# Two accumulators for the depthwise convolution, gate units moved into the channel stage, and weights fetched one stage ahead

## The chip, the cores and the metric

The kernel runs on all 8 cores of one Trainium2 chip. The metric is the device time of the slowest core in microseconds (us), and the time given for a kernel is the median of its runs.

## What is computed

One layer of a hybrid encoder over two sequences (1024 and 2048 positions, 1024 channels), all in fp32: RMSNorm, one wide input projection, a state-space branch (depthwise convolution of five taps over x, B and C, silu, chunked scans in both directions, a silu gate, RMSNorm), a branch of attention in dilated windows (rotated q and k, three window patterns, a silu gate), one output projection, a residual and a last RMSNorm.

```python
h = rms_norm(x, norm_in)
q, k, v, z_attn, z_ssd, xbc, dt_f, dt_b = split(h @ w_in)
xbc = silu(conv5(xbc, conv_w) + conv_b)            # x, B and C
y_ssd = rms_norm((scan_fwd + scan_bwd + d_skip * x) * silu(z_ssd), norm_ssd)
y_attn = dilated_mixture(rotary(q), rotary(k), v) * silu(z_attn)
y = rms_norm(x + concat(y_ssd, y_attn) @ w_out, norm_f)
```

## The kernel before, in words

Each core owns 416 positions (slots) of one sequence and, with halos, walks all the positions that its outputs need: five segments, four of 416 columns and one of 384. Channels lie on the partitions. A fp32 product is made of three passes of eight matmuls (`product`, lines 116 to 121): weights and activations are split into a high and a low part, and high times high, low times high and high times low are summed in PSUM. ACT casts the high part of a weight (line 159), GpSimd (POOL) subtracts for the low part (line 163), and a ring of two raw buffers is fed by SP (`WeightRing`, lines 133 to 164).

Five stages follow each other, each a block with all engines meeting at its end.

The channel stage (`channel_phase`) projects dt, B, x, C and the state-space gate zs. The order of units is a string; each unit has one group (zs, C) or five (B, x), and every engine walks the same numbers. A group's product lands in one of two PSUM banks (chan_out) and ACT takes it: a plain copy into u for a convolution (lines 391 and 394), a silu into zs (line 381). When a unit's five pieces are in u, VectorE (DVE) convolves the whole row of 2096 columns in `convolve`: halo pieces (lines 564 to 567; 557 and 558 for C), the first tap with the bias (line 578, TENSOR_SCALAR), then four accumulating taps (line 582, SCALAR_TENSOR_TENSOR), all into the one tile acc. ACT applies silu to acc (line 399) at the number two after the unit's end, where the end is the last group plus a lag given by a table. SP stores the core's own columns. For x, TensorE (PE) then turns the pieces into positions on partitions (`turn`, line 685, tile tr with two buffers), VectorE multiplies each turned piece with its decay (`weigh`, line 595, into xw), TensorE adds up the states (`add_state`, line 700) and VectorE combines them (`combine`, lines 605 and 609). Which group these chores follow stands in a short plan per kind, as the numbers after the unit's end:

```python
plan = {"x": ((3, "turn", 0), (3, "turn", 1), (4, "turn", 2), (4, "turn", 3), (4, "state", 1), (4, "state", 2),
              (5, "turn", 4), (5, "state", 3), (6, "state", 4)),
```

On VectorE the order is weigh (this unit), convolve (the next unit), combine (this unit). The units stand in this order:

```python
order = "dt0 B0 zs0 zs1 zs2 zs3 zs4 zs5 x0 zs6 x1 x2 x3 B1 x4 x5 x6 x7 zs7 C0 C1"
```

The value stage (`value_phase`) multiplies all positions with four quarters of the value weights, with the chunked scans between. Its SP code fetches a quarter in four pieces of 256 KB (line 840), and the first quarter goes out between the loads of B, C, rows and entries (lines 877 to 884). ACT casts (line 959), TensorE multiplies (line 1110).

The key stage (`key_phase`) does, for each of eight pairs of heads, q (one group), k (five groups) and za (one group, the gate of attention); in the last pair k, q, za. A q or k group is rotated by a chain: ACT copies it out plain (line 1334), SP starts four DMAs that swap its halves (line 1247), VectorE multiplies by cos (1347) and sin (1349) and adds (1355), ACT reorders it, SP stores it in its natural order and as k_by or q_by. The gate takes silu on ACT (line 1326) and a store (line 1283). Two raw weights are fetched when the stage begins (line 150).

The window stage does the attention of each pair (its first product stands on line 1506), the output stage the last projection.

Of the kernel before, what the change touches and what calls it, by code (L numbers as in the profile page):

```python
# [22 lines left out]
P = 128  # L23
D = 1024
# [108 lines left out]
class WeightRing:  # L133


    def __init__(self, nc, mem, t_in, units):
        self.nc, self.t_in, self.units = nc, t_in, units
        self.raw = [mem.sbuf(f"w_raw{i}", [P, KT, P]) for i in range(2)]
        self.hi = [mem.sbuf(f"w_hi{i}", [P, KT, P], F32R) for i in range(2)]
        self.lo = [mem.sbuf(f"w_lo{i}", [P, KT, P], F32R) for i in range(2)]  # L140
        self.w_in = mem.ring("w_in", 2)
        self.w_high, self.w_low = mem.sems("w_high", "w_low")
# [24 lines left out]
def channel_phase(nc, c, t_in, h_hi, h_lo, keep, scratch):  # L167
# [3 lines left out]
    first = {"dt": None, "B": W_B, "x": W_X, "C": W_C, "zs": W_ZS}  # L171

    order = "dt0 B0 zs0 zs1 zs2 zs3 zs4 zs5 x0 zs6 x1 x2 x3 B1 x4 x5 x6 x7 zs7 C0 C1"

    lag = {("B", 0): 9, ("B", 1): 1, ("x", 4): 1, ("x", 0): 2, ("x", 1): 1, ("x", 2): 1, ("x", 3): 1, ("x", 7): 1, ("C", 0): 2, ("C", 1): 2}
    units = [Unit(name[:-1], int(name[-1]), None if name == "dt0" else first[name[:-1]] + int(name[-1])) for name in order.split()]
    groups, convs = [], []
    for n, unit in enumerate(units):
        unit.number = n
        cuts = {"C": [own_with_halo], "zs": [segment(0)]}.get(unit.kind, [segment(g) for g in range(SEGS)])  # L180
# [30 lines left out]
    with ExitStack() as stack:  # L211
# [3 lines left out]
        u_t = [mem.sbuf(f"u{i}", [P, U_W]) for i in range(2)]  # L215
        acc = mem.sbuf("acc", [P, CONV_W])
# [17 lines left out]
        dt_in, dt_folded, dt_steps, dt_act, sums_ready, rows_turned, rows_out = mem.sems(  # L234
            "dt_in", "dt_folded", "dt_steps", "dt_act", "sums_ready", "rows_turned", "rows_out")


        dt_chan = acc[0:2 * DTW, 0:SLOTS]
# [25 lines left out]
        ident_in, mats_in, tables_in = mem.sems("ident_in", "mats_in", "tables_in")  # L264
# [31 lines left out]

        def channel_of(unit):
# [6 lines left out]
        def _(sp):  # L304
            for t in range(NTILES):
# [8 lines left out]
                if t == 3:  # L314
                    sp.dma_start(dt_raw[:, :, :], t_in["w_dt"]).then_inc(dt_w_in, 16)
                    weights.fetch(sp, 0)
                if t == 11:
                    weights.fetch(sp, 1)
                    sp.dma_start(c["mats"][:, P:CONST_W], t_in["mats"][:, P:CONST_W]).then_inc(mats_in, 16)
            for name in ("params", "flags", "side"):  # L320
                sp.dma_start(c[name][:, :], t_in[name]).then_inc(tables_in, 16)
            sp.dma_start(bias[:, :], t_in["dt_bias"].to_broadcast([Q, DTW])).then_inc(dt_in, 16)
            sp.dma_start(rate[:, :], t_in["a_log"].to_broadcast([Q, DTW])).then_inc(dt_in, 16)
            stored_zs = 0

            def store_conv(unit):
# [4 lines left out]
                sp.dma_start(at[first:first + P, :], acc[:, 0:OWN]).then_inc(own_stored, 16)  # L331

            for number in numbers:
                unit, g, cut = groups[number] if number < len(groups) else (None, None, None)
                if g == 0 and unit.number >= 1:
                    weights.fetch(sp, unit.number + 1)
                if number == dt_end + 10:
# [11 lines left out]
                if unit and unit.kind == "zs":  # L349
                    sp.wait_ge(taken, number + 1)  # L350
                    sp.dma_start(scratch["zs"][unit.j * P:(unit.j + 1) * P, :], zs[unit.j % 2][:, :]
# [5 lines left out]
            for i in range(2):  # L357
                sp.wait_ge(zs_stored[i], 16 * PAIRS // 2)

        @block.gpsimd  # L360
        def _(pool):
            for i in range(2):
                nc.gpsimd.memset(u_t[i][:, (SEGS - 1) * SEG_W + SEG_LEN[-1] + 2 * HALO:U_W], 0.0).then_inc(zeroed, 1)
            pool.wait_ge(dt_w_high, 1)
# [6 lines left out]
        def _(act):  # L371
            def take(number):
# [5 lines left out]
                elif unit.kind == "zs":  # L378

                    act.wait_ge(zs_stored[unit.j % 2], 16 * (unit.j // 2))  # L380
                    nc.scalar.activation(zs[unit.j % 2][:, :], bank[:, 0:OWN], ACT.Silu).then_inc(taken, 1)
                else:
                    if g == 0 and unit.conv == 1:

                        act.wait_ge(dt_steps, dt_free)
                    if g == 0 and unit.conv >= 2:

                        act.wait_ge(convolved, unit.conv - 1)
                    u = u_t[unit.conv % 2]
                    if unit.kind == "C":  # L390
                        nc.scalar.copy(u[:, 0:SEG_W], bank[:, 0:SEG_W]).then_inc(taken, 1)
                    else:
                        at = g * SEG_W + HALO
# [1642 lines left out]
```

## Time and profile before

| | us |
|---|---|
| median of 3 runs | 1246.22 (1242.78 to 1316.41) |
| the profiled execution's own time | 1243.05 |
| its span on the slowest core | 1240.9 (cores 1223.3 to 1240.9) |
| busy: TensorE, VectorE, ACT, POOL | 1121.2, 650.4, 455.9, 215.3 |

The span goes from the first to the last instruction of the slowest core in the profiled execution; the own time holds what lies around it as well. Stages by the timeline: channel to 424, value to 678, key to 951, then windows and output. PE is TensorE, DVE VectorE, POOL GpSimd, SP the engine that starts the transfers. A row of a timeline gives the start, the duration, the engine, the line and the tiles; several equal instructions in a row are drawn together, and in brackets stands the engine's idle time before it and what ended it.

### The profile page before, as it was taken

How to read it: one execution, taken by the hardware profiler on the slowest of the kernel's cores; microseconds unless marked ns; L12 is line 12 of the kernel's file. 1: busy time of each engine (PE TensorE's matmuls, PEld its weight loads, DVE VectorE, ACT ScalarE, POOL GpSimd, SP SyncE). 2: the span in 40 equal slices, each digit the busy share in tenths (PEclk: the TensorE clock that was granted, in tenths of full speed). 3: DMA queues.
4: the chain of work that ended last, by engine and by line, in shares of the span. 5: the costliest groups of instructions: out<-in, count | busy, mean ns of one | idle time of the engine just before them, and what ended most of it. 6: DMA issues, size and time to landing. Idle time of an engine off the chain costs nothing. (4 is left out here: it accounts for less than half of the span.)

```text
span 1240.9 us, 20784 instructions; the slowest of 8 cores (1223.3 to 1240.9 us)
## 1 busy us (share of the span) xinstructions
PE 1121.2 (90%) x8454; PEld 1016.1 (82%) x8454; DVE 650.4 (52%) x1112; ACT 455.9 (37%) x929; POOL 215.3 (17%) x124
## 2 busy tenths in 40 slices
PE   3799999999898489999997999998997799996997
PEld 2688999999898379889896999998996477775775
DVE  4556745667566434466550254444454466665843
ACT  6554231212222133344432343333333556563312
POOL 1003120001001013131320222222120000002630
PEclk9898999999999689999999999998998799998999
DMA  6433111110011364535342455565443977553611
GB/s 174 117 86 101 63 63 36 36 35 29 31 36 42 96 147 126 136 118 157 98 128 71 172 158 158 157 208 162 155 146 112 259 219 242 167 177 92 198 51 55
DMA packets 99845, 149.35 MB, mean 120 GB/s; under 512 B 13055, under 2 KB 79791, under 8 KB 97575
## 3 DMA queue, kind: packets, MB, share of 16 engines
q1 hardware_dynamic: 99751, 148.03, 40.1%
q8 instruction: 67, 1.10, 0.4%
q14 instruction: 27, 0.22, 0.1%
HBM read 100.79 MB, written 37.11 MB: 111 GB/s over the span
## 5 line engine op out<-in xcount | busy, mean ns | idle before, releaser
L1110 PE MATMUL value_out<-value_hi,h_hi 128*128 128x256 f32 x512 | 151.4, 296 | 21.4 <-ACT value_hi L959 21.4
L1110 PE MATMUL value_out<-value_hi,h_lo 128*128 128x256 f32 x512 | 145.3, 284 | 0.0
L1110 PE MATMUL value_out<-value_lo,h_hi 128*128 128x256 f32 x512 | 145.2, 284 | 0.0
L1110 PEld LDWEIGHTS value_out<-value_hi,h_hi 128*128 128x128 f32 x512 | 97.9, 191 | 28.1 <-ACT value_hi L959 21.8
L112 PE MATMUL key_out<-h_hi,key_w_hi 128*128 128x416 f32 (+1 forms) x448 | 96.5, 359 | 18.5 <-ACT key_w_hi L159 18.5
L582 DVE SCALAR_TENSOR_TENSOR chan_acc<-chan_u,all_params,chan_acc 128x2096 f32<-128x2096 f32 (+1 forms) x48 | 105.5, 2197 | 1.7
L163 POOL TENSOR_TENSOR chan_w_lo<-chan_w_raw,chan_w_hi 128x1024 fp32r<-128x1024 f32 x20 | 51.3, 2567 | 316.9 <-ACT chan_w_hi L159 316.9
L112 PE MATMUL chan_out<-h_hi,chan_w_hi 128*128 128x416 f32 (+2 forms) x480 | 104.6, 360 | 1.3 <-ACT chan_w_hi L159 1.3
L112 PEld LDWEIGHTS key_out<-h_hi,key_w_hi 128*128 128x128 f32 x448 | 84.7, 193 | 22.4 <-issue 11.1
L112 PE MATMUL chan_out<-h_lo,chan_w_hi 128*128 128x416 f32 (+2 forms) x480 | 101.2, 353 | 0.0
L1110 PEld LDWEIGHTS value_out<-value_hi,h_lo 128*128 128x128 f32 x512 | 98.0, 191 | 2.4 <-issue 2.4
L112 PE MATMUL chan_out<-h_hi,chan_w_lo 128*128 128x416 f32 (+2 forms) x480 | 99.8, 350 | 0.0
L1110 PEld LDWEIGHTS value_out<-value_lo,h_hi 128*128 128x128 f32 x512 | 98.2, 192 | 0.6 <-POOL value_lo L918 0.6
L163 POOL TENSOR_TENSOR key_w_lo<-key_w_raw,key_w_hi 128x1024 fp32r<-128x1024 f32 x24 | 59.0, 2458 | 210.4 <-ACT key_w_hi L159 210.4
L112 PE MATMUL key_out<-h_lo,key_w_hi 128*128 128x416 f32 (+1 forms) x448 | 94.9, 354 | 0.0
L1349 DVE TENSOR_TENSOR key_by_sin<-key_swapped,key_table 128x416 f32<-128x416 f32 (+1 forms) x48 | 41.5, 864 | 101.6 <-DMA key_swapped<-key_plain 101.6
L112 PE MATMUL key_out<-h_hi,key_w_lo 128*128 128x416 f32 (+1 forms) x448 | 93.0, 349 | 0.0
L394 ACT COPY chan_u<-chan_out 128x416 f32<-128x416 f32 (+1 forms) x50 | 25.1, 502 | 180.1 <-PE chan_out L112 176.5
L112 PEld LDWEIGHTS chan_out<-h_lo,chan_w_hi 128*128 128x128 f32 x480 | 90.3, 191 | 1.1
L112 PEld LDWEIGHTS chan_out<-h_hi,chan_w_hi 128*128 128x128 f32 x480 | 87.5, 191 | 2.6 <-issue 1.6
L112 PEld LDWEIGHTS chan_out<-h_hi,chan_w_lo 128*128 128x128 f32 x480 | 89.0, 189 | 0.7
L112 PEld LDWEIGHTS key_out<-h_lo,key_w_hi 128*128 128x128 f32 x448 | 85.1, 192 | 1.2
(239 smaller groups left out, 2026.7 us busy)
## 6 DMA issues: line engine op xcount, KB each, us to landing
key_w_raw<-w_tiles SPq DMA_DIRECT2D x24, 512.0 KB, 5.1
chan_w_raw<-w_tiles SPq DMA_DIRECT2D x20, 512.0 KB, 3.9
s_v<-value_staged SPq DMA_DIRECT2D x36, 256.0 KB, 3.0
s_k_by<-key_k SPq DMA_DIRECT2D x8, 1152.0 KB, 4.6
key_swapped<-key_plain SPq DMA_DIRECT2D x160, 52.0 KB, 2.0
win_v<-s_v SPq DMA_DIRECT2D x8, 1024.0 KB
out_raw<-w_out SPq DMA_DIRECT2D x16, 512.0 KB, 3.4
value_rows<-s_rows SPq DMA_DIRECT2D x32, 169.0 KB
```

What stands on the lines that cost most here:

```text
L112: last = nc.tensor.matmul(out, w[:, k, :], columns(h[:, k, :]), start=start and k == 0, stop=stop and k == KT - 1)
L163: self.nc.gpsimd.tensor_tensor(self.lo[n % 2][:, :, :], self.raw[n % 2][:, :, :], self.hi[n % 2][:, :, :].bitcast(F32), ALU.subtract).then ...
L394: nc.scalar.copy(u[:, at:at + SEG_LEN[g]], bank[:, 0:SEG_LEN[g]]).then_inc(taken, 1)
L582: nc.vector.scalar_tensor_tensor(acc[:, 0:w], u[:, k:k + w], conv_w[:, ct, k:k + 1], acc[:, 0:w], ALU.mult, ALU.add).then_inc(tapped if k ...
L1110: last = nc.tensor.matmul(bank, h[:, k, cut], w[:, k, :], start=k == 0 and w is hi and h is h_hi and i % 2 == 0, stop=k == KT - 1 and w is ...
L1349: nc.vector.tensor_tensor(by_sin[:, 0:n], swapped[m % 2][:, 0:n], table[:, 1, at:at + n], ALU.mult).then_inc(sin_done, 1)
```

## The change

Five edits are made together.

1. There are two accumulators, acc0 and acc1, used in turn. ACT, which takes a group out of PSUM, makes a second pass that writes weight times value plus bias of the middle tap straight into the accumulator. VectorE's TENSOR_SCALAR goes, and it adds the other four taps. What VectorE waited for before it wrote into acc (the turns of the unit before, its store) is now waited for by ACT, for the unit two before.
2. C0 and C1 follow x7 at once and live in parts of u0. VectorE convolves both straight after it has combined x6, ahead of x7's weighing.
3. The eight gate units za leave the key stage and stand last in the channel stage, after zs7, in the buffers of zs. In the key stage only q and k are left (k, q in the last pair).
4. The tile u1 now lives through three stages under the name carry. Near the end of the channel stage it takes the first quarter of the raw value weights (four DMAs of 256 KB), in the last quarter of the value stage the first two raw weights of the key stage. The fetches at the start of both stages go.
5. Smaller ones: the parameters are loaded earlier, tables share a semaphore, x0's lag is 1 instead of 2, and the window stage loads the k and q of the pair after next before the values of the next.

```diff
-    order = "dt0 B0 zs0 zs1 zs2 zs3 zs4 zs5 x0 zs6 x1 x2 x3 B1 x4 x5 x6 x7 zs7 C0 C1"
+    order = "dt0 B0 zs0 zs1 zs2 zs3 zs4 zs5 x0 zs6 x1 x2 x3 B1 x4 x5 x6 x7 C0 C1 zs7 za0 za1 za2 za3 za4 za5 za6 za7"
...
-        u_t = [mem.sbuf(f"u{i}", [P, U_W]) for i in range(2)]
-        acc = mem.sbuf("acc", [P, CONV_W])
+        u_t = [mem.sbuf("u0", [P, U_W]), shared_u]
+        carry = shared_u[:, 0:KT * 2 * P]
+        acc = [mem.sbuf(f"acc{i}", [P, CONV_W]) for i in range(2)]
...
+                if number == len(groups) - 4:
+
+                    sp.wait_ge(convolved, len(convs) - GROUPS)
+                    for k in range(0, KT, 2):
+                        sp.dma_start(carry.rearrange("p (k n) -> p k n", k=KT)[:, k:k + 2, :], t_in["w_value"][0, :, k:k + 2, :]
+                                     ).then_inc(value_in[k // 2], 16)
...
-                        act.wait_ge(convolved, unit.conv - 1)
-                    u = u_t[unit.conv % 2]
+                        act.wait_ge(convolved, min(unit.conv, len(convs) - GROUPS) - 1)
+                        if unit.kind != "C":
+                            act.wait_ge(turned, last_turn(convs[unit.conv - 2]) + 1)
+                            act.wait_ge(own_stored, 16 * (unit.conv - 1))
+                    u, summed_to, ct = before_conv(unit), after_conv(unit), channel_of(unit)
...
+                    nc.scalar.activation(to, of, ACT.Identity, scale=conv_w[:, ct, HALO:HALO + 1], bias=conv_b[:, ct:ct + 1]
+                                         ).then_inc(taken, 1)
...
-                nc.vector.tensor_scalar(acc[:, 0:w], u[:, 0:w], conv_w[:, ct, 0:1], conv_b[:, ct:ct + 1], ALU.mult, ALU.add
-                                        ).then_inc(tapped, 1)
-                for k in range(1, TAPS):
-                    dve.wait_ge(tapped, n * (TAPS - 1) + k)
-                    nc.vector.scalar_tensor_tensor(acc[:, 0:w], u[:, k:k + w], conv_w[:, ct, k:k + 1], acc[:, 0:w],
+                for i, k in enumerate(k for k in range(TAPS) if k != HALO):
+                    if i:
+                        dve.wait_ge(tapped, n * (TAPS - 2) + i)
+                    nc.vector.scalar_tensor_tensor(to[:, 0:w], u[:, k:k + w], conv_w[:, ct, k:k + 1], to[:, 0:w],
                                                    ALU.mult, ALU.add).then_inc(tapped if k < TAPS - 1 else convolved, 1)
...
-                if n + 1 < len(convs):
+                if n + 1 < len(convs) and convs[n + 1].kind != "C":
                     convolve(convs[n + 1])
                 if unit.kind == "x":
                     combine(unit)
+                if n + 2 == len(convs) - GROUPS:
+                    for last in convs[-GROUPS:]:
+                        convolve(last)
...
+                if tick == (quarters - 1) * ticks // quarters + KT:
+                    for i, tile in enumerate((W_Q, W_K)):
+                        sp.wait_ge(w_low, (quarters - 1) * KT + KT // 2 * (i + 1))
+                        sp.dma_start(carry.rearrange("p (i k n) -> p i k n", i=2, n=P)[:, i, :, :], t_in["w_tiles"][tile]
+                                     ).then_inc(key_in[i], 16)
...
-             for kind, at in ((("q", W_Q), ("k", W_K), ("za", W_ZA)) if j < PAIRS - 1 else (("k", W_K), ("q", W_Q), ("za", W_ZA)))]
+             for kind, at in ((("q", W_Q), ("k", W_K)) if j < PAIRS - 1 else (("k", W_K), ("q", W_Q)))]
...
             for p in range(PAIRS):
+                load_kq(p + 2)
                 load_v(p + 1)
-                load_kq(p + 2)
```

Three places show what moves. The first is VectorE from the convolution of x7 on, before the change: the taps of x7 (L582, 2096 columns), combine of x6 (L605, L609), the four weighings of x7 (L595), C0's convolution (416 columns) and combine of x7; C1's convolution follows with the same four rows.

```order
L582 SCALAR_TENSOR_TENSOR chan_acc<-chan_u,all_params,chan_acc 128x2096 x4
L605 TENSOR_TENSOR chan_by_side<-chan_st,all_flags 128x512 x2
L609 TENSOR_REDUCE chan_state<-chan_by_side 128x256
L595 TENSOR_TENSOR chan_xw<-chan_tr,chan_weight 104x512 x3
L595 TENSOR_TENSOR chan_xw<-chan_tr,chan_weight 96x512
L557 TENSOR_SCALAR chan_u<-chan_u,all_flags 128x2
L558 TENSOR_SCALAR chan_u<-chan_u,all_flags 128x2
L578 TENSOR_SCALAR chan_acc<-chan_u,all_params 128x416
L582 SCALAR_TENSOR_TENSOR chan_acc<-chan_u,all_params,chan_acc 128x416 x4
L605 TENSOR_TENSOR chan_by_side<-chan_st,all_flags 128x512 x2
L609 TENSOR_REDUCE chan_state<-chan_by_side 128x256
```

And after the change, from the same taps on (L614 are taps, L637 and L641 combine, L627 weighing, L596 and L597 C's halos):

```order
L614 SCALAR_TENSOR_TENSOR chan_acc<-all_carry,all_params,chan_acc 128x2096 x4
L637 TENSOR_TENSOR chan_by_side<-chan_st,all_flags 128x512 x2
L641 TENSOR_REDUCE chan_state<-chan_by_side 128x256
L596 TENSOR_SCALAR chan_u<-chan_u,all_flags 128x2
L597 TENSOR_SCALAR chan_u<-chan_u,all_flags 128x2
L614 SCALAR_TENSOR_TENSOR chan_u<-chan_u,all_params 128x416 x4
L596 TENSOR_SCALAR chan_u<-chan_u,all_flags 128x2
L597 TENSOR_SCALAR chan_u<-chan_u,all_flags 128x2
L614 SCALAR_TENSOR_TENSOR chan_u<-chan_u,all_params 128x416 x4
L627 TENSOR_TENSOR chan_xw<-chan_tr,chan_weight 104x512 x3
L627 TENSOR_TENSOR chan_xw<-chan_tr,chan_weight 96x512
```

Both convolutions of C moved from behind the weighings of x7 to ahead of them, and the TENSOR_SCALAR rows are gone.

The second is TensorE at the end of the channel stage, before: the products of C1 (L112), then the turns (L685) and states (L700) of x7 in one run, and after that nothing more of this stage.

```order
L112 MATMUL chan_out<-h_hi,chan_w_hi 128x420 x8
L112 MATMUL chan_out<-h_lo,chan_w_hi 128x420 x8
L112 MATMUL chan_out<-h_hi,chan_w_lo 128x420 x8
L685 MATMUL chan_tr<-all_mats,chan_acc 104x128 x16
L700 MATMUL chan_st<-chan_xw,chan_b_tok 128x128 x8
L685 MATMUL chan_tr<-all_mats,chan_acc 96x128 x4
L700 MATMUL chan_st<-chan_xw,chan_b_tok 128x128 x8
```

And after the change, from the last third of za0's product on (L720 turns, L735 states; the products of 416 columns are gate units):

```order
L112 MATMUL chan_out<-h_hi,chan_w_lo 128x416 x8
L720 MATMUL chan_tr<-all_mats,chan_acc 104x128 x8
L112 MATMUL chan_out<-h_hi,chan_w_hi 128x416 x8
L112 MATMUL chan_out<-h_lo,chan_w_hi 128x416 x8
L112 MATMUL chan_out<-h_hi,chan_w_lo 128x416 x8
L720 MATMUL chan_tr<-all_mats,chan_acc 104x128 x8
L735 MATMUL chan_st<-chan_xw,chan_b_tok 128x128 x8
L112 MATMUL chan_out<-h_hi,chan_w_hi 128x416 x8
L112 MATMUL chan_out<-h_lo,chan_w_hi 128x416 x8
L112 MATMUL chan_out<-h_hi,chan_w_lo 128x416 x8
L720 MATMUL chan_tr<-all_mats,chan_acc 96x128 x4
L735 MATMUL chan_st<-chan_xw,chan_b_tok 128x128 x4
```

The same turns and states stand between products of gate units, and four more gate units follow.

The third is SP, the queue of transfers, where the value stage begins, before (value_raw are the raw value weights, value_rows and value_entry the scan's tables):

```order
L840 DMA value_raw<-w_value 128x512
L883 DMA value_b_own<-s_bc 128x416
L884 DMA value_c_own<-s_bc 128x2x416
L840 DMA value_raw<-w_value 128x512
L877 DMA value_rows<-s_rows 104x416
L879 DMA value_entry<-s_rows 64x416
```

And after, from the fetch of the value weights in the channel stage on (s_za is a gate's store; the two branches are the end of the stage):

```order
L363 DMA all_carry<-w_value 128x512 x4
L379 DMA s_za<-chan_zs 128x416
L153 DMA chan_w_raw<-w_tiles 128x1024
L376 DMA s_state<-chan_state 128x256
L379 DMA s_za<-chan_zs 128x416 x3
L214 UNCONDITIONAL_BRANCH
L870 UNCONDITIONAL_BRANCH
L916 DMA value_b_own<-s_bc 128x416
L917 DMA value_c_own<-s_bc 128x2x416
L911 DMA value_rows<-s_rows 104x416
L913 DMA value_entry<-s_rows 64x416
```

The four pieces of value weights moved ahead of the stage's end, behind two gate stores, and B and C are the first loads of the value stage.

## Rows read from the trace of the kernel before

**Rows 1.** Waits of PE: engine, line and what it waited for; us in total, times, longest.

```profile
PE value_out L1110 <- ACT value_hi L959: 21.4, 2, 16.8
PE key_out L112 <- ACT key_w_hi L159: 18.5, 9, 10.3
...
PE chan_tr L685 <- ACT chan_acc L399: 7.8, 3, 3.4
```

**Rows 2.** Timeline of PE, key stage: start, its first products, two groups, the window's first.

```profile
683.95 3.14 PE L112 MATMUL key_out<-h_hi,key_w_hi 128*128 128x416 f32 x8 [10.27 <-ACT key_w_hi L159]
...
835.01 1.68 PE L112 MATMUL key_out<-h_hi,key_w_hi 128*128 128x416 f32 x8
...
839.56 1.57 PE L112 MATMUL key_out<-h_hi,key_w_hi 128*128 128x384 f32 x8
...
958.30 3.42 PE L1506 MATMUL win_sc<-all_first_k_near,all_first_q_near 64*104 64x232 f32 x16 [7.45 <-PEq L1211]
```

**Rows 3.** Windows of 2 us: busy us of PE, PEld, DVE, ACT, POOL; PEclk; DMA share; GB/s.

```profile
404.00:406.00 2.00, 2.00 (x11) 1.39 (x10) 1.22 (x2) 0.23 (x1) 0.00 (x0) 0.50 0.79 251
...
446.00:448.00 2.00, 2.00 (x12) 2.00 (x11) 0.00 (x0) 0.96 (x2) 1.46 (x3) 0.50 0.42 150
```

**Rows 4.** Timeline of PE: 16 states of x5, then the end of channel, start of value.

```profile
347.58 1.95 PE L700 MATMUL chan_st<-chan_xw,chan_b_tok 104*128 104x128 f32 x16
...
397.38 1.71 PE L112 MATMUL chan_out<-h_hi,chan_w_lo 128*128 128x420 f32 x8
402.51 3.88 PE L685 MATMUL chan_tr<-all_mats,chan_acc 128*104 128x128 f32 x16 [3.43 <-ACT chan_acc L399]
...
428.09 0.58 PE L1110 MATMUL value_out<-value_hi,h_hi 128*128 128x256 f32 x1 [16.75 <-ACT value_hi L959]
...
443.36 0.58 PE L1110 MATMUL value_out<-value_hi,h_hi 128*128 128x256 f32 x1 [4.66 <-ACT value_hi L959]
```

**Rows 5.** Timeline of SP, last store of the channel stage and first issue of the value stage.

```profile
421.31 0.43 SPq L348 DMA_DIRECT2D s_state<-chan_state  x1
424.00 0.33 SPq L840 DMA_DIRECT2D value_raw<-w_value  x1
```

**Rows 6.** Lines 578 and 582: duration in ns (minimum/median/maximum), first and last start, forms.

```profile
L578 DVE TENSOR_SCALAR chan_acc<-chan_u,all_params x12: 496/1371/3439, 138.4 to 417.1; 128x2096 f32<-128x2096 f32 x10, 128x416 f32<-128x416 f32 x2
...
L582 DVE SCALAR_TENSOR_TENSOR chan_acc<-chan_u,all_params,chan_acc x48: 651/2402/4541, 139.8 to 419.7; 128x2096 f32<-128x2096 f32 x40, 128x416 f32<-128x416 f32 x8
```

**Rows 7.** Timeline of DVE: the four accumulating taps of x7, the first weighing of x7.

```profile
388.16 11.85 DVE L582 SCALAR_TENSOR_TENSOR chan_acc<-chan_u,all_params,chan_acc 128x2096 f32<-128x2096 f32 x4
...
404.50 0.69 DVE L595 TENSOR_TENSOR chan_xw<-chan_tr,chan_weight 104x512 f32<-104x512 f32 x1 [1.32 <-PE chan_tr L685]
```

**Rows 8.** Timeline of POOL: two low parts of weights.

```profile
384.62 2.40 POOL L163 TENSOR_TENSOR chan_w_lo<-chan_w_raw,chan_w_hi 128x1024 fp32r<-128x1024 f32 x1 [26.93 <-ACT chan_w_hi L159]
390.52 2.41 POOL L163 TENSOR_TENSOR chan_w_lo<-chan_w_raw,chan_w_hi 128x1024 fp32r<-128x1024 f32 x1 [3.51 <-ACT chan_w_hi L159]
```

**Rows 9.** DMA issues, 418 to 426: size of one, median us to landing.

```profile
value_c_own<-s_bc SPq DMA_DIRECT2D x1, 416.0 KB, 5.2
```

**Rows 10.** Timeline of ACT, start of the key stage: the first cast.

```profile
682.85 1.05 ACT L159 CAST key_w_hi<-key_w_raw 128x1024 fp32r<-128x1024 f32 x1 [4.76 <-DMA key_w_raw<-w_tiles]
```

**Rows 11.** Timeline of SP, end of the key stage: swaps of q7, store of q_by.

```profile
946.49 2.36 SPq L1247 DMA_DIRECT2D key_swapped<-key_plain  x4
...
952.43 0.72 SPq L1262 DMA_DIRECT2D s_q_by<-key_q  x1
```

**Rows 12.** DMA issues of the key stage: size of one, median us to landing.

```profile
s_q_by<-key_q SPq DMA_DIRECT2D x8, 256.0 KB, 2.0
```

**Rows 13.** Lines of DVE in the key stage: busy us, mean ns, idle before, releasers.

```profile
L1349 DVE TENSOR_TENSOR key_by_sin<-key_swapped,key_table 128x416 f32<-128x416 f32 (+1 forms) x48 | 41.5, 864 | 101.6 <-DMA key_swapped<-key_plain 101.6
L1355 DVE TENSOR_TENSOR key_done<-key_by_cos,key_by_sin 128x416 f32<-128x416 f32 (+1 forms) x48 | 40.6, 847 | 11.8 <-DMA s_k_near<-key_done 7.3 <-DMA s_q_near<-key_done 3.1 <-DVE key_by_sin L1349 0.2
L1347 DVE TENSOR_TENSOR key_by_cos<-key_plain,key_table 128x416 f32<-128x416 f32 (+1 forms) x48 | 39.5, 823 | 56.8 <-ACT key_plain L1334 52.7
```

More of the change, by code:

```diff
@@ L295, in turned_half, with gate_of, before_conv, after_conv @@
             return bank[:, 0:half_k * TILE_LEN[t // CHUNKS]].rearrange("p (k n) -> p k n", k=half_k)
+        def gate_of(unit):
+            return unit.j + (PAIRS if unit.kind == "za" else 0)
+        def before_conv(unit):
+            return u_t[0][:, D * unit.j:D * unit.j + SEG_W] if unit.kind == "C" else u_t[unit.conv % 2][:, :]
+        def after_conv(unit):
+            at = D * unit.j + D // 2
+            return u_t[0][:, at:at + OWN] if unit.kind == "C" else acc[unit.conv % 2][:, :]
+        def last_turn(unit):
+            return max(turn_of[unit, g] for g in range(SEGS) if (unit, g) in turn_of)
         def channel_of(unit):
@@ L684, in turn @@
                     at = g * SEG_W + j * n
-                    last = nc.tensor.transpose(tr[number % 2][0:n, j * P:(j + 1) * P], acc[:, at:at + n], ident)
+                    last = nc.tensor.transpose(tr[number % 2][0:n, j * P:(j + 1) * P], acc[unit.conv % 2][:, at:at + n], ident)
                 last.then_inc(turned, 1)
@@ L885, in _ @@
                          ).then_inc(bc_in, 16)
-            fetch(0, 2)
             load_rows(0)
-            for k in range(4, KT, 2):
-                fetch(0, k)
             load_ssd(0)
@@ L1206, in key_phase @@
             unit.groups.append(len(groups))
-            if unit.kind != "za":
-                turns[len(groups)] = len(turns)
+            turns[len(groups)] = len(turns)
             groups.append((unit, g))
@@ L1218, in key_phase @@
         q4 = mem.sbuf("q4", [P, 4, 4, 32])
-        za = [mem.sbuf(f"za{i}", [P, OWN]) for i in range(2)]
         out = [mem.psum(f"out{i}") for i in range(4)]
@@ L1276, in _ @@
                         first_pair_load(sp, t_in, scratch, first, first_in)
-                if number in turns:
-                    swap(number)
-                if number >= 1 and number - 1 in turns:
+                swap(number)
+                if number >= 1:
                     store(number - 1)
-                if unit.kind == "za":
-                    sp.wait_ge(taken, number + 1)
-                    sp.dma_start(scratch["za"][unit.j * P:(unit.j + 1) * P, :], za[unit.j % 2][:, :]).then_inc(za_stored[unit.j % 2], 16)
+            store(len(groups) - 1)
             sp.wait_ge(natural_stored, 16 * natural_stores(len(rotated)))
@@ L1286, in _ @@
             sp.wait_ge(q_stored, 16 * PAIRS)
-            for i in range(2):
-                sp.wait_ge(za_stored[i], 16 * PAIRS // 2)
         @block.gpsimd
@@ L1323, in _ @@
                 act.wait_ge(out_ready, number + 1)
-                if unit.kind == "za":
-                    act.wait_ge(za_stored[unit.j % 2], 16 * (unit.j // 2))
-                    nc.scalar.activation(za[unit.j % 2][:, :], out[number % 4][:, 0:OWN], ACT.Silu).then_inc(taken, 1)
-                else:
-                    m = turns[number]
-                    if m >= 2:
-                        act.wait_ge(cos_done, m - 1)
-                        act.wait_ge(swaps[m % 2], 16 * 4 * (m // 2))
-                    n = SEG_LEN[g]
-                    nc.scalar.copy(plain[m % 2][:, 0:n], out[number % 4][:, 0:n]).then_inc(taken, 1)
-                if number >= 1 and number - 1 in turns:
+                m = turns[number]
+                if m >= 2:
+                    act.wait_ge(cos_done, m - 1)
+                    act.wait_ge(swaps[m % 2], 16 * 4 * (m // 2))
+                n = SEG_LEN[g]
+                nc.scalar.copy(plain[m % 2][:, 0:n], out[number % 4][:, 0:n]).then_inc(taken, 1)
+                if number >= 1:
                     order(number - 1)
+            order(len(groups) - 1)
         @block.vector
```

107 lines of the change are left out of this document (55 added, 52 removed).

## The prediction

> **What bounds the kernel now.** I read the waits of TensorE first. Of its idle time, four gaps lie in what the change touches: two waits for value_hi (21.4 us, one of 16.8), nine for key_w_hi (18.5, one of 10.3), three for the silu of a convolution (7.8, the longest 3.4) [rows 1], and the gap ahead of the window stage (7.45) [rows 2]. Between them TensorE runs products back to back: in the key stage a 416-column group starts 4.55 us after the last one (835.01 to 839.56) [rows 2]. So the end is set by products, by the gaps at stage changes, and by half-clock stretches after gaps: the granted clock is 0.50 in 404:406 and in 446:448 [rows 3].
>
> Second, the timeline of TensorE where the channel stage ends. C1's products end at 399.1 (397.38 + 1.71). TensorE waits 3.43 for x7's silu, does x7's turns and states from 402.51, then has nothing to do until 428.09 [rows 4]: VectorE still convolves C0 and C1, the last stores go out (421.31), the stage changes (424.00) [rows 5], and only then is a raw value weight fetched. These 29.0 us hold 6.3 of full-clock work: 20 turns by 16 in 3.88 at half clock are 2.4, 32 states by 1.95 for 16 are 3.9 [rows 4].
>
> The four gaps are the price to win back. What speaks against winning it all is VectorE's work ahead of x7's turns, and the chain of the key rotation once nothing stands between keys.
>
> **The change part by part.** The sum goes against the profiled execution's own 1243.05 us (span 1240.9), 0.3% under the median of 1246.22 and beside the lowest time shown, 1242.78.
>
> *a. Middle tap by ACT, two accumulators.* Per convolution VectorE loses one TENSOR_SCALAR, 1.37 in the median [rows 6]; the four taps that stay are 2.40 each. The next convolution doesn't begin earlier otherwise: the DVE order still has weigh, convolve, combine, and each weighing needs the turned pieces. The two waits for silu that precede the one at 402.51 hold 7.8 - 3.4 = 4.4, so one of 3.4 and one of 1.0 [rows 1]: the first shrinks by 1.37, the second goes. **-2.4**. The bounds are 0 (if ACT's extra pass, one more per group, makes the last piece late by as much) and -4.4. ACT's pass is covered: it has a 4.55 us product to do it in.
>
> *b. Tail of the channel stage.* With zs7 and za0 to za7 behind C1 the chores of x7 and the convolutions of C lie beside products. 29.0 go; 6.3 of x7's work come back between gate products; at the end stands what must follow the last product: za7's silu and its store's issue, the 2.7 from the last store to the stage change (421.31 to 424.00) [rows 5], and the first cast, 4.0 together (the 1.3 beside the 2.7 are an estimate). The gate products themselves, 8 x 4.55 = 36.4 [rows 2], only move here from the key stage (f). **-18.7**.
>
> *c. A new wait in that tail.* VectorE now does conv x7, combine x6, then C0 and C1, and only then weigh x7. TensorE turns two pieces of x7 after za0, and the fourth piece needs a buffer that only the first weighing frees. On the old clock TensorE wants it at 399.1 + 4.55 (za0) + 4.55 (za1) and the turns between, about 409.5. VectorE: conv x7's first tap could start at 384.8 (388.16 - 3.43); four taps are 9.7 alone. The old row shows 11.85 for the four, and the tap setting 3.43 instead of 1.37 [rows 6, 7]: POOL's low parts of weights (384.62 and 390.52, 2.40 and 2.41) lie exactly there [rows 8]. Each costs VectorE 2.1 to 2.4. Before, no low part came after 390.5, since C1 was the last unit; now one comes with each 4.55 us unit, eight more of them. Best: two of them beside conv x7, so 384.8 + 9.7 + 4.3 = 398.8, combine 3.2 (from 400.0 to 403.2, the first weighing's 404.50 less its 1.32 idle [rows 7]) = 402.0, the two C convolutions at 8 x 0.65 + 1 = 6.2 with two low parts = 412.5; with 0.7 for the weighing the wait is 3.7. Worst: three beside conv x7, one beside combine, two beside C, 417.5, a wait of 8.7. I take the middle, 6.2, and a half-clock stretch behind it as after the 3.43 at 402.51 (granted 0.50 [rows 3], some 5.5 us of it, so 2.7). **+8.9**; the ends are 0 and 11.4.
>
> [...] The trace shows the tap at 3.43 and the accumulating tap at up to 4.54 beside a low part, 1.37 and 2.40 without [rows 6 to 8]. [...]
>
> *d. Value's first quarter fetched ahead.* The first wait is in b. The second, 4.66 at 443.36 [rows 4], came from raw weights behind the rows and entries in the queue; it goes, and the half clock after it (0.50 in 446:448 [rows 3], 5.4 us of it, 2.7) with it. But b and c now have to be waited for: c's load landed 5.2 after its issue [rows 9], products before its first use last about 3; I take +1.2 (0 to 2.5). **-6.2**; bounds 0 and -7.4.
>
> *e. Key's first two weights ahead.* The cast at 682.85 waited 4.76 for its DMA [rows 10]; 0.6 stay for waking. **-4.1**; 0 to -4.8.
>
> *f. Key stage without gates.* From 683.95 to 950.85 (958.30 - 7.45) it takes 266.9 [rows 2]. 36.4 of products leave. What stays: 40 k groups and 8 q groups, 8 x (4 x 4.55 + 4.20) + 8 x 4.55 = 215.4 (4.20 is 384 of 416 columns), 1.8 for the cold start (eight products in 3.14 instead of 1.68 [rows 2]) and 3 of waits, where the old eight short waits for key_w_hi held 18.5 - 10.3 = 8.2 [rows 1]; with no one-group gate before a q, each fetch has a five-group unit to hide behind. 220.2, so 266.9 - 36.4 - 220.2 = 10.3 won. **-10.3**; 0 to -13.
>
> *g. End of the key stage.* The last group is now q7, whose whole rotation is exposed. Before, from its first swap to the store of q_by were 5.94 (946.49 to 952.43), from there to the window 5.87 [rows 2, 11]. After the last product: a copy (0.6, estimate) + 5.94 + 5.87 = 12.4 at most; if the store lands in its median 2.0 rather than beside the big one, 9.4 (8.5 + 0.9 for the stage change) [rows 12]. Middle 10.9 instead of 7.45: **+3.5**; +1.9 to +5.
>
> The window stage's new load order (next pair's keys before values) and the parameters loaded earlier are costed at nothing: window loads lie under the pair before; ±1.
>
> Sum: -2.4 - 18.7 + 8.9 - 6.2 - 4.1 - 10.3 + 3.5 = **-29.3**, 1213.8.
>
> **The rivals.**
> *No tail wait.* If the low parts slip between VectorE's instructions, or ACT and POOL run ahead, c is 0: 1213.8 - 8.9 = 1205. [...] Against: C0 and C1 stand ahead of weighing by order, and even the best case gives 3.7.
>
> *Rotation sets the key stage, mildly.* The sums per group of the rotation's rows on VectorE, 41.5 + 40.6 + 39.5 busy and 101.6 + 11.8 waiting for DMAs, over 48 are 4.90 [rows 13], above the 4.55 of a product. Gates gave it air; without them 48 x 4.90 = 235.2 instead of 220.2 gives 1229. Against: part of the 101.6 is waiting because the product itself had not come.
>
> *Slower: rotation holds its present pace.* If the 48 rotations need 266.9/48 = 5.56 each whatever TensorE does (swap DMAs queued behind stores on SP, two buffers each), the key stage stays at 266.9 while the gates' 36.4 are added to the channel stage: 1213.8 + 46.7 = 1260. It turns slower than before from (220.2 + 29.3)/48 = 5.2 per group. For it: by_cos waits 56.8 as well [rows 13]. Against: no wait of TensorE inside a k unit in the old rows, only for weights [rows 1].
>
> *It doesn't do what it says.* Accumulators bring nothing (a is 0), the value start waits for b, c and rows in place of weights (d is 0): 1213.8 + 2.4 + 6.2 = 1222.
>
> **How the numbers follow.** Forecast 0.60, with its own range 1206 to 1221; no tail wait 0.15; part of it missing (1222) 0.10; mild rotation (1229) 0.10; slower 0.05. About 2% can be told from no change here, that is 1218. Faster takes the no-wait case and 0.52 of the forecast's 0.60: 0.67. Within: the rest of it, 1222, 1229: 0.28. Slower 0.05. The range for 8 in 10 leaves out the slower case and parts of the two ends: 1203 to 1229.
>
> **What would show it.** Right: one wait of TensorE for VectorE's weighing (about 6 us) a unit or two after za0, and half clock behind it; last gate product to first value product about 4; no wait of 4.66 for value_hi but a short one for b or c; first key product under 2 after the stage's first instruction; key stage near 220; 10 to 11 before the window. Wrong: waits of TensorE inside k units for ACT's plain copies, a key stage of 235 or more, or waits in the channel stage's middle that grew with ACT's second pass.

## The result, and the profile after

The changed kernel takes 1227.45 us (median of 4 runs, 1226.7 to 1228.15). Against the kernel before on the same chip its time is 0.9865 of it, interval 0.9847 to 0.9883; measured again beside the later runs, 0.9829 (0.9786 to 0.9873). It is faster, by 1.4 to 1.7% or 17 to 21 us, not by the 2.4% (29.3 us) of the sum. The forecast of 1214 was 13 too low, and the change stays within the 2% that the prediction took as no change, a case to which it gave 0.28. (Some runs of the kernel before were disturbed, so the ratio is the number to use.)

The profiled execution took 1227.54, span 1225.7. The slowest core is now core 5; before it was core 1. Both stand here with the spans of after, in us and with the mean granted clock:

```profile
core 1: 1212.8 us, clock 0.970
...
core 5: 1225.7 us, clock 0.960
```

Core 1 came down from 1240.9 to 1212.8, that is 28.1, nearly the sum of the forecast, which was made from its rows. The time is that of the slowest core, and that is another one here: core 5 was at 1230.4 before and came down by 4.7. But which core is last changes from run to run of the same kernel: in the other three runs of the changed kernel core 1 took 1225.6, 1207.3 and 1224.9. So neither the 28.1 nor the 4.7 is what the change did to that core, and a stage has to be read on all eight cores. The next table does that: stretches between first and last starts of TensorE's products, worked out from each core's timeline, median of the eight cores with the lowest and the highest in brackets.

| stretch | before | after |
|---|---|---|
| first channel product to first value product | 398.5 (395.8 to 402.0) | 420.7 (416.8 to 426.3) |
| first value product to first key product | 252.2 (247.6 to 255.9) | 246.7 (244.6 to 249.8) |
| first to last key product | 263.4 (262.6 to 266.5) | 225.8 (224.5 to 227.4) |
| last key product to the window's first | 7.4 (6.9 to 7.8) | 10.0 (9.9 to 11.2) |
| window's first to the output stage's first | 184.4 (181.4 to 187.1) | 185.1 (182.8 to 189.7) |
| span of the core | 1233.3 | 1215.8 |

With the 36.4 of gate products moved from the third row to the first, the rows changed by -14.2, -5.5, -1.2, +2.6 and +0.7; the median core lost 17.5.

Now the waits of TensorE after, on core 5, that answer to [rows 1] and [rows 2] (us in total, times, longest):

```profile
PE key_out L112 <- ACT key_w_hi L162: 11.3, 2, 6.0
PE win_sc L1528 <- PEq L1245: 10.1, 1, 10.1
...
PE chan_tr L720 <- DVE chan_xw L627: 5.1, 1, 5.1
...
PE value_out L1145 <- ACT value_hi L994: 3.5, 1, 3.5
PE chan_tr L720 <- ACT chan_acc L440: 2.0, 1, 2.0
PE value_e_ps L1162 <- DMA value_c_own<-s_bc: 1.7, 1, 1.7
```

The 16.8 for value_hi is 3.5, the 10.3 for key_w_hi at the stage's start 6.0, and the silu waits of 7.8 are one of 2.0. New are 5.1 for VectorE's weighing and 1.7 for the load of C, as foretold; the gap before the window grew to 10.1. But key_w_hi shows a second wait, 11.3 less 6.0, which the forecast has not.

First the expected one. VectorE and POOL at the end of the channel stage, after (start, duration):

```profile
397.85 2.40 DVE L614 SCALAR_TENSOR_TENSOR chan_acc<-all_carry,all_params,chan_acc 128x2096 f32<-128x2096 f32 x1
400.17 1.28 DVE L637 TENSOR_TENSOR chan_by_side<-chan_st,all_flags 128x512 f32<-128x512 f32 x2
401.48 2.07 DVE L641 TENSOR_REDUCE chan_state<-chan_by_side 128x256 f32<-128x1024 f32 x1
...
403.85 4.72 DVE L614 SCALAR_TENSOR_TENSOR chan_u<-chan_u,all_params 128x416 f32<-128x416 f32 x4
...
408.87 6.72 DVE L614 SCALAR_TENSOR_TENSOR chan_u<-chan_u,all_params 128x416 f32<-128x416 f32 x4
415.52 1.28 DVE L627 TENSOR_TENSOR chan_xw<-chan_tr,chan_weight 104x512 f32<-104x512 f32 x2
```

```profile
398.42 4.10 POOL L166 TENSOR_TENSOR chan_w_lo<-chan_w_raw,chan_w_hi 128x1024 fp32r<-128x1024 f32 x1 [2.80 <-ACT chan_w_hi L162]
404.22 2.52 POOL L166 TENSOR_TENSOR chan_w_lo<-chan_w_raw,chan_w_hi 128x1024 fp32r<-128x1024 f32 x1 [1.71 <-ACT chan_w_hi L162]
410.03 2.40 POOL L166 TENSOR_TENSOR chan_w_lo<-chan_w_raw,chan_w_hi 128x1024 fp32r<-128x1024 f32 x1 [3.29 <-ACT chan_w_hi L162]
412.81 2.34 POOL L166 TENSOR_TENSOR chan_w_lo<-chan_w_raw,chan_w_hi 128x1024 fp32r<-128x1024 f32 x1 [0.37 <-ACT chan_w_hi L162]
```

The reader sees C0's four taps in 4.72 and C1's in 6.72, where 2.6 (four of 0.65 [rows 6]) is what they take alone: one low part lies beside C0 (404.22), two beside C1 (410.03 and 412.81). Combine (L637, L641) has a low part beside it from 398.42 to 402.52 and takes 3.4 from 400.17 to 403.55, against the 3.2 of part c; the last tap before it takes its 2.40, and the low part is the one that grew, to 4.10. So combine was not held, and the worst case of part c was too long by the low part that it put beside combine. The Trainium skill (SBUF — State Buffer, section Who interferes with whom) says that a VectorE instruction with at most one SBUF input, outside the two-port modes, and on trn2 a reduction don't contend with GpSimd. Combine, two multiplications of a PSUM source and a reduction, agrees with it here. The TENSOR_SCALAR tap of the kernel before had one SBUF input too and took 3.43 beside a low part, 1.37 in the median [rows 6], so that the rule holds for both only with its condition on the modes; no run here shows in which mode that tap ran. TensorE waits 5.10 for VectorE's weighing, which comes behind all this:

```profile
416.34 1.07 PE L720 MATMUL chan_tr<-all_mats,chan_acc 128*104 128x128 f32 x4 [5.10 <-DVE chan_xw L627]
417.20 3.62 PE L735 MATMUL chan_st<-chan_xw,chan_b_tok 104*128 104x128 f32 x16
```

and runs on at half clock (16 states in 3.62 instead of 1.95 [rows 4]). Two windows of 2 us, behind this wait and behind the one in the key stage (columns as in [rows 3]), show the granted clock at 0.50, the lower of its two levels (1.2 GHz):

```profile
418.00:420.00 2.00, 2.00 (x12) 2.00 (x11) 0.69 (x1) 0.00 (x0) 0.00 (x0) 0.50 0.00 0
...
848.00:850.00 2.00, 2.00 (x7) 1.90 (x7) 2.00 (x1) 0.00 (x0) 1.98 (x1) 0.50 0.48 119
```

The wait for weighing was 3.1 to 5.3 on the eight cores.

Then the one that was not expected. In the middle of the key stage SP issues the six loads of the first pair, 2.4 MB, between two rotations. SP, then VectorE, ACT and TensorE there:

```profile
821.15 0.34 SPq L1220 DMA_DIRECT2D all_first_mask_a<-mask_a  x1
...
823.02 0.49 SPq L1223 DMA_DIRECT2D all_first_k_by<-s_k_by  x1
...
824.67 2.60 SPq L1277 DMA_DIRECT2D key_swapped<-key_plain  x4
```

```profile
835.16 0.59 DVE L1371 TENSOR_TENSOR key_by_sin<-key_swapped,key_table 128x416 f32<-128x416 f32 x1 [10.20 <-DMA key_swapped<-key_plain]
```

```profile
836.41 0.93 ACT L1337 COPY key_k<-key_done 128x416 f32<-128x416 f32 x1 [10.81 <-DVE key_done L1377]
...
846.50 1.04 ACT L162 CAST key_w_hi<-all_carry 128x1024 fp32r<-128x1024 f32 x1
```

```profile
847.69 3.11 PE L112 MATMUL key_out<-h_hi,key_w_hi 128*128 128x416 f32 x8 [5.35 <-ACT key_w_hi L162]
```

The swaps are issued at 824.67 right behind the loads (k_by alone is 1152 KB). VectorE waits 10.20 for them; ACT, which takes, orders and casts in one order, stands 10.81 behind VectorE and casts the next weight only at 846.50; TensorE waits 5.35 and starts at half clock, eight products in 3.11 instead of 1.68 [rows 2]. On the eight cores the wait is 5.4 to 7.8. The landing times of that stretch say the same (size, median us to landing; over the whole key stage the median of a swap is 2.0):

```profile
key_swapped<-key_plain SPq DMA_DIRECT2D x8, 52.0 KB, 7.3
...
s_q_by<-key_q SPq DMA_DIRECT2D x1, 256.0 KB, 8.2
```

### The profile page after: what moved, and what is told of

Read it like the earlier page. It is cut to its first block and busy times, and to the rows that moved or that the text cites. A ratio compares the mean times of both kernels' runs of the same rounds, so it can differ in the third digit from the quotient of the medians.

```text
span 1225.7 us, 20822 instructions; the slowest of 8 cores (1205.9 to 1225.7 us)
## 1 busy us (share of the span) xinstructions
PE 1121.7 (92%) x8454; PEld 1016.9 (83%) x8454; DVE 634.2 (52%) x1100; ACT 484.1 (39%) x979; POOL 223.4 (18%) x128
## 5 line engine op out<-in xcount | busy, mean ns | idle before, releaser
L166 POOL TENSOR_TENSOR chan_w_lo<-chan_w_raw,chan_w_hi 128x1024 fp32r<-128x1024 f32 x28 | 79.9, 2856 | 341.6 <-ACT chan_w_hi L162 341.6
L112 PE MATMUL chan_out<-h_hi,chan_w_hi 128*128 128x416 f32 (+2 forms) x544 | 119.0, 361 | 1.3 <-ACT chan_w_hi L162 1.3
L112 PE MATMUL chan_out<-h_hi,chan_w_lo 128*128 128x416 f32 (+2 forms) x544 | 114.1, 352 | 0.1
L112 PE MATMUL chan_out<-h_lo,chan_w_hi 128*128 128x416 f32 (+2 forms) x544 | 114.0, 352 | 0.0
L112 PEld LDWEIGHTS chan_out<-h_lo,chan_w_hi 128*128 128x128 f32 x544 | 102.0, 190 | 0.6
L112 PEld LDWEIGHTS chan_out<-h_hi,chan_w_hi 128*128 128x128 f32 x544 | 99.9, 192 | 3.1 <-issue 1.8
L112 PEld LDWEIGHTS chan_out<-h_hi,chan_w_lo 128*128 128x128 f32 x544 | 101.1, 188 | 1.6 <-POOL chan_w_lo L166 0.5
L112 PE MATMUL key_out<-h_hi,key_w_hi 128*128 128x416 f32 (+1 forms) x384 | 82.7, 359 | 11.3 <-ACT key_w_hi L162 11.3
L1844 POOL TENSOR_TENSOR out_w_lo<-out_raw,out_w_hi 128x1024 fp32r<-128x1024 f32 x16 | 41.1, 2592 | 242.1 <-ACT out_w_hi L1854 242.1
L112 PEld LDWEIGHTS key_out<-h_hi,key_w_hi 128*128 128x128 f32 x384 | 73.4, 194 | 12.6 <-ACT key_w_hi L162 6.2
L112 PE MATMUL key_out<-h_lo,key_w_hi 128*128 128x416 f32 (+1 forms) x384 | 80.4, 352 | 0.0
L112 PE MATMUL key_out<-h_hi,key_w_lo 128*128 128x416 f32 (+1 forms) x384 | 79.5, 349 | 0.0
L627 DVE TENSOR_TENSOR chan_xw<-chan_tr,chan_weight 104x512 f32<-104x512 f32 (+1 forms) x32 | 22.0, 689 | 99.3 <-PE chan_tr L720 91.9
L112 PEld LDWEIGHTS key_out<-h_lo,key_w_hi 128*128 128x128 f32 x384 | 72.5, 191 | 0.8
L112 PEld LDWEIGHTS key_out<-h_hi,key_w_lo 128*128 128x128 f32 x384 | 71.3, 188 | 0.6
```

The lines of the kernel that those rows point to most:

```text
L112: last = nc.tensor.matmul(out, w[:, k, :], columns(h[:, k, :]), start=start and k == 0, stop=stop and k == KT - 1)
L166: self.nc.gpsimd.tensor_tensor(self.lo[n % 2][:, :, :], self.raw[n % 2][:, :, :], self.hi[n % 2][:, :, :].bitcast(F32), ALU.subtract).then ...
L627: nc.vector.tensor_tensor(xw[nth % 2][0:n, :, :].rearrange("p j (h d) -> p j h d", d=DH), tr[number % 2][0:n, :].rearrange("p (j h d) -> p ...
L1844: nc.gpsimd.tensor_tensor(w_lo[n % cut_ring][:, :], raw[n % raw_ring][:, :], w_hi[n % cut_ring][:, :].bitcast(F32), ALU.subtract).then_inc ...
```

## The experiments

All ratios are to the kernel before, timed on the same chip. Stretches are those of the table above, medians of the eight cores.

**1. First pair's loads in pieces (run spread).**

```diff
-                        first_pair_load(sp, t_in, scratch, first, first_in)
+                        pieces = number
...
                     store(number - 1)
+                if pieces is not None and (number - pieces) % 2 == 0 and number - pieces < 18:
+                    first_pair_load(sp, t_in, scratch, first, first_in, (number - pieces) // 2)
```

The function now issues one load, the one of number nth, with k_by cut into four parts.

> The changed kernel, but the six loads of the first pair (2.4 MB, issued together in the middle of the key stage) go out in nine pieces, one after every second group. Theory A, those loads hold the swap transfers of the rotation, which now has no gate unit to catch up in: TensorE's wait for key_w_hi in the middle of the key stage (5.4 to 7.8 us by core) goes with the half clock behind it, the stretch from the first key product to the window's first falls from 235 to 237 to about 228, and the time by 7 to 9 us, to about 1219. Rival B, the rotation chain is slower than the products and any hold only shows where it is behind: the wait moves to a later unit, the stretch stays at 234 or more, the time within 2 us of 1227.

Measured: 0.9776 (0.9749 to 0.9802), some 7 to 11 us less than the changed kernel. First to last key product 217.6 (217.2 to 218.4) instead of 225.8; every other stretch as after. TensorE's waits from 690 to 940:

```profile
PE win_sc L1533 <- PEq L1247: 9.8, 1, 9.8
PE key_out L112 <- ACT key_w_hi L162: 6.5, 1, 6.5
```

Only the start's wait for key_w_hi is left. Theory A holds, B falls: the rotation itself keeps up with products without gates, 217.6 where the products (215.6) and the cold start (1.5) alone make 217.1.

**2. The same in the kernel before (run before_spread).**

> The kernel before with the first pair's loads in nine pieces. Theory A: with gates between the keys the same loads cost 0 to 5 us by core and the half clock behind them, so 2 to 5 us go, to about 1240. Rival B: no change, 1244 within 2.

Measured: 0.9979 (0.9959 to 0.9999), and 263.0 for the key stage instead of 263.4. The ratio leaves 0 to 5 us, the stretch says 0.4, so A's 2 to 5 are not there in the key stage. Before, the wait in the middle was 2.4 to 5.1 by core; with the pieces one to three waits of 1.0 to 2.6 stand at unit starts on seven of the eight cores instead. They are no waits for weight fetches: at each of them ACT's cast starts without idle time, right behind an ordering that waited for VectorE. So it is the rotation again, held in smaller portions. Why the same pieces leave no such wait in run spread was not tried.

**3. The gates back in the key stage (run gates_back).** Edit 3 undone in the changed kernel. The fetch of the first value weights, which stood four groups ahead of the channel stage's end (second pair of lines), then comes behind its last group:

```diff
-    order = "dt0 B0 zs0 zs1 zs2 zs3 zs4 zs5 x0 zs6 x1 x2 x3 B1 x4 x5 x6 x7 C0 C1 zs7 za0 za1 za2 za3 za4 za5 za6 za7"
+    order = "dt0 B0 zs0 zs1 zs2 zs3 zs4 zs5 x0 zs6 x1 x2 x3 B1 x4 x5 x6 x7 C0 C1 zs7"
...
-                if number == len(groups) - 4:
+                if number == len(groups) + 1:
...
-             for kind, at in ((("q", W_Q), ("k", W_K)) if j < PAIRS - 1 else (("k", W_K), ("q", W_Q)))]
+             for kind, at in ((("q", W_Q), ("k", W_K), ("za", W_ZA)) if j < PAIRS - 1 else (("k", W_K), ("q", W_Q), ("za", W_ZA)))]
```

> The changed kernel with edit 3 undone: the gate units za stand in the key stage again (the value weights are then fetched at the end of the channel stage). By the marks of the eight cores the move brought 11 us in the channel stage and lost 1.5 in the key stage: about 1237. By the sum of the prediction (b, c, f, g together -16.6) it would be about 1244. If the gates were the air of the rotation, the wait in the middle of the key stage falls back to 0 to 5 us.

Measured: 0.9897 (0.9868 to 0.9925), 1235.51 in the median. That is 4 to 9 us slower than the changed kernel, by which of its two ratios one takes: the move is worth less than either reckoning. Channel to value takes 390.1, the key stage 264.1, the gap before the window 6.5. The move thus costs the channel stage 30.6 for 36.4 of products, takes 38.3 from the key stage and adds 3.5 behind it: 5.8 and 1.9 won, 3.5 lost. The later fetch of this run doesn't set the start of the value stage: on all cores ACT's first cast of the value stage waits for the stage to change, as in the changed kernel, and not for a load. The other edits had already won 8.4 of the tail without it (398.5 to 390.1). TensorE's waits from 690 to 945:

```profile
PE win_sc L1539 <- PEq L1246: 6.8, 1, 6.8
PE key_out L112 <- ACT key_w_hi L162: 6.3, 5, 3.9
```

The wait in the middle is 3.9 here (1.8 to 4.7 by core), 5.4 to 7.8 without gates. In the old order a gate unit, which needs no rotation, follows the held units: 4.55 us in which products go on and the chain catches up. With it the wait is about 2 shorter in the median of the cores.

**4. The convolutions of C behind the weighings (run c_late).**

```diff
+                if n + 1 == len(convs) - GROUPS:
+                    for last in convs[-GROUPS:]:
+                        convolve(last)
                 if n + 1 < len(convs) and convs[n + 1].kind != "C":
                     convolve(convs[n + 1])
...
-                if n + 2 == len(convs) - GROUPS:
-                    for last in convs[-GROUPS:]:
-                        convolve(last)
```

Their lag goes from 2 to 5.

> The changed kernel, but VectorE convolves C0 and C1 after the weighings of x7 (with their silu and stores three groups later). Theory, the new wait of the channel tail comes from the two convolutions standing ahead of the weighings: TensorE's wait for VectorE's weighing (3.1 to 5.3 us by core) goes, the time falls by 3 to 6 us, to about 1223. Rival, low parts of weights hold VectorE in either order: a wait of 2 us or more stays at a turn of x7, the time within 2 us of 1227.

Measured: 0.9782 (0.9752 to 0.9811), 6 to 10 us less than the changed kernel by its two ratios, where 3 to 6 was expected. Channel to value 414.0 instead of 420.7, so 6.7 for the wait and the half clock behind it, where part c had 8.9. No wait for weighing is left. VectorE's tail in this kernel:

```profile
395.58 1.28 DVE L637 TENSOR_TENSOR chan_by_side<-chan_st,all_flags 128x512 f32<-128x512 f32 x2
...
401.70 0.69 DVE L627 TENSOR_TENSOR chan_xw<-chan_tr,chan_weight 104x512 f32<-104x512 f32 x1 [2.73 <-PE chan_tr L720]
...
413.92 0.69 DVE L627 TENSOR_TENSOR chan_xw<-chan_tr,chan_weight 96x512 f32<-96x512 f32 x1 [5.12 <-PE chan_tr L720]
...
414.91 4.73 DVE L614 SCALAR_TENSOR_TENSOR chan_u<-chan_u,all_params 128x416 f32<-128x416 f32 x4
...
419.94 4.74 DVE L614 SCALAR_TENSOR_TENSOR chan_u<-chan_u,all_params 128x416 f32<-128x416 f32 x4
```

The taps of C0 and C1 are still held by a low part each (4.73 and 4.74), but nobody waits for them.

**5. Both together (run both).**

> The changed kernel with the first pair's loads in nine pieces and C0 and C1 convolved after x7's weighings. If the two holds are separate, their gains add: by the medians of the cores' marks 6.7 in the channel stage and 8.2 in the key stage, so about 15 less than the changed kernel, a ratio near 0.967 to the kernel before. If removing one moves the other wait, under 10.

Measured: 0.9707 (0.968 to 0.9735), 1212.41 in the median. Channel 414.5, key stage 217.2: 6.2 and 8.6 less than the changed kernel, together 14.8 where 15 was expected, so the two waits are separate. (The ratio is 0.004 above the 0.967 of the expectation.)

**6. The tap on VectorE again (run both_tap_dve).**

```diff
-                    nc.scalar.activation(to, of, ACT.Identity, scale=conv_w[:, ct, HALO:HALO + 1], bias=conv_b[:, ct:ct + 1]
-                                         ).then_inc(taken, 1)
...
+                nc.vector.tensor_scalar(to[:, 0:w], u[:, HALO:HALO + w], conv_w[:, ct, HALO:HALO + 1], conv_b[:, ct:ct + 1], ALU.mult, ALU.add
+                                        ).then_inc(tapped, 1)
```

> The kernel of run both with edit 1's tap undone: VectorE makes the middle tap again, ACT copies each group once, two accumulators stay. Theory, as in part a: two silu waits of TensorE grow back, +2.4, and x7's convolution, which stands ahead of the weighings, is later by 1.4 to 3.4, of which the channel tail shows what is over its slack: 2 to 5 us slower than run both. Rival: ACT's second pass cost as much as VectorE saved, no change within 1.

Measured: 0.9731 (0.9699 to 0.9763), channel stage 416.8 instead of 414.5. The intervals overlap; the stretch says +2.3, and the silu waits on the slowest core say +2.9 (both_tap_dve, then both, 300 to 420):

```profile
PE chan_tr L717 <- ACT chan_acc L436: 4.9, 3, 3.4
```

```profile
PE chan_tr L720 <- ACT chan_acc L440: 2.0, 1, 2.0
```

**7. Early fetches undone (run both_no_carry).** The four pieces of value weights and the first two key weights are fetched when their stage begins, in the order of before.

> The kernel of run both with edit 4's early fetches undone: value and key weights are fetched when their stage begins. By the prediction (d 6.2, e 4.1, and 3.6 of b, since the first cast would wait for the raw weights again) 14 us slower than run both. By the marks of all cores (value and key start 5.5 instead of 10.3) about 9 slower.

Measured: 0.9768 (0.974 to 0.9796), 7.6 above run both by the ratios. Channel to value +4.0, value to key +1.4. TensorE's waits from 400 to 720, slowest core:

```profile
PE key_out L112 <- ACT key_w_hi L162: 11.2, 1, 11.2
PE value_out L1139 <- ACT value_hi L988: 10.2, 2, 9.6
```

Edit 4 is worth about half of the 14 that the prediction's terms give, and a little less than the 9 that the stretches of all cores gave.

**8. One gate as the last key unit (run both_one_gate).** Only za7 goes back, behind q7.

> The kernel of run both with one gate unit, za7, as the last unit of the key stage instead of the channel stage's. As in part g: its product covers part of q7's rotation, so the stretch from the last product to the window's first falls from 10 to about 7 and the time by 3. Rival: the stores of q7 and of the gate set the end of the stage anyway, no change within 1.

Measured: 0.9667 (0.963 to 0.9703), 1208.07 in the median, the fastest version here, though its interval and that of run both overlap. Channel 408.9 (5.6 less), key stage 222.4 (5.2 more), gap before the window 6.2 instead of 10.0: 4.2 less in these three. The window's first product:

```profile
914.12 3.42 PE L1543 MATMUL win_sc<-all_first_k_near,all_first_q_near 64*104 64x232 f32 x16 [5.86 <-PEq L1248]
```

**9 and 10. The changed kernel again, and its window loads in the old order (runs after_again, win_order).**

> The changed kernel once more, beside the kernel before in five rounds, as the anchor for the other runs: a ratio of 0.9865 within 0.003 if the first measurement stands, and by the marks the same stretches per core within 1 us.

> The changed kernel with the load order of the window stage undone (values of the next pair first, then keys of the one after). By the prediction it costs nothing: within 1 us of the changed kernel, the stretch from the window's first product to the output's within the spread of the cores (183 to 190). Rival: the keys loaded early push the value loads back, then this run is 2 us or more faster.

Measured: 0.9829 (0.9786 to 0.9873) and 0.9819 (0.9777 to 0.9862). The first is 0.0036 below the first measurement, just outside the 0.003 expected, and the intervals meet; its stretches are within 1 us but for the key stage (227.2, +1.4). The load order can't be told from nothing, as costed: 185.8 against 184.6 from window to output.

## Why the prediction was wrong, step by step

- **a** (-2.4): right. One silu wait of 2.0 is left of 4.4 in the middle, and undoing the tap gives 2.3 back. ACT's second pass is not wholly covered: early in the stage one wait of TensorE for a group to be taken, 0.69 before, is 1.29 on every core.
- **b and c** (-18.7 and +8.9, together with a -12.2): -14.2 on the median core. From the end of the last gate product to the first value product it is 3.5 where 4.0 was worked out. The wait for weighing came where it was put, at the fourth piece of x7 after za1, 3.1 to 5.3 instead of 6.2; with the half clock it is worth 6.7 instead of 8.9. Combine was not held; the worst case there had put a low part beside it.
- **d and e** (-10.3): -5.5. The second value wait and its half clock were read from core 1, whose 4.66 [rows 4] was the largest: the other cores waited 0 to 2.4 there, and core 1 is the 255.9 at the upper end of the row. The wait for C came, 1.7 on core 5 and 0.4 to 2.6 by core, where 1.2 was put. e itself fits: from last value to first key product 10.1 went to 6.2 on the median core.
- **f** (-10.3): the step that failed, -1.2. Two mistakes lie in it. The base was core 1 with 266.5 from first to last product, 3.1 above the median. And of what stays I put 3 of waits for the key stage, because I read the eight short waits for key_w_hi before as waits for fetches, which a five-group unit would hide. They were waits for the rotation: on core 1 the seven of them over 0.3 us stand behind a cast that ACT starts with at most 0.25 us of idle time, behind its work for the rotation, so the raw weight lay ready. The longest of them, before, is the hold by the first pair's loads:

```profile
850.50 0.90 ACT L1312 COPY key_k<-key_done 128x416 f32<-128x416 f32 x1 [1.82 <-DVE key_done L1355]
...
851.21 1.04 ACT L159 CAST key_w_hi<-key_w_raw 128x1024 fp32r<-128x1024 f32 x1
...
852.40 3.11 PE L112 MATMUL key_out<-h_hi,key_w_hi 128*128 128x416 f32 x8 [3.92 <-ACT key_w_hi L159]
```

  The gate ahead of it had hidden part of that hold. Without gates it is a wait of 5.4 to 7.8 with half clock behind, 8.2 in all (run spread); the other short waits are gone, though not for the reason that f gave. (Two slips in f's sum cancel: the products are 215.6 and not 215.4, the cold start by its rows 1.5 and not 1.8.)
- **g** (+3.5): +2.6, and giving one gate back takes 3.8 off the gap.
- The rival of a mildly slow rotation named the place but not the mechanism: its pace is not the limit (217.6 once the loads are in pieces), one burst ahead of it is. The slower rival falls with it, though the argument against it, that the old rows show waits for weights alone, rests on the misreading in f. That 1227.45 lies inside the range for 8 in 10 (1203 to 1229) is luck: the upper end came from this rival's 1229, while the forecast's own range ended at 1221. The key stage, 225.8, lies between the sign for right (near 220) and the sign for wrong (235).

Added up: the sum's -29.3, with 5.6 for the hold beyond the 3 that f had (225.8 instead of 220.2), 3.1 and 3.7 for core 1's stretches above the median in f and d, gives -16.9; the median core's span fell by 17.5, and the small differences in between nearly cancel. The slowest core lay 7.6 above the median before and 9.9 after, so its span fell by 15.2.

## What to carry to other kernels

A unit that feeds no chain behind it is also the place where a chain catches up: before it is moved, look for what holds that chain now and then (a burst of loads in its queue), and price that hold without the cover. Where the time is that of the slowest of several cores, read each stretch on all of them: the slowest core's own waits are in part the luck of that run, and in the next run another core is last. Work that an engine does ahead of what another waits for should go behind it (here 6.7 us for eight small instructions), and big loads should go out in pieces between the small transfers that something waits for, where nothing else covers the hold: in the kernel before, the same pieces won 0.4 us of the key stage.

## What the hardware showed beyond that

A swap of 52 KB, which lands in 2.0 us, landed in a median of 7.3 behind 2.4 MB of loads on the same queue, and the store of q_by in 8.2. Four accumulating taps of 416 columns, 2.6 alone, took 4.72 beside one POOL subtraction and 6.72 beside two, while combine beside one took 1.28 for its two multiplications from PSUM and 2.07 for its reduction, 1.28 and 1.93 without.
